# Differential attention: probabilities turned three steps behind their scores, the first query tile's rows finished in the head loop

**Trace summary.** One profiled execution on the slowest core, in us unless ns is written; L12 is line 12 of the kernel. 1 busy time (PEld: TensorE's weight loads), 2 busy tenths in 40 slices (PEclk: granted clock), 3 DMA queues, 4 the chain that ended last, 5 costly groups with the idle time before them and its releaser, 6 DMA issues.

```text
span 2286.6 us, 20144 instructions
## 1 busy us (share of the span) xinstructions
PE 2033.0 (89%) x7273; PEld 947.9 (41%) x7273; DVE 656.2 (29%) x1736; ACT 421.2 (18%) x875; POOL 592.7 (26%) x606
## 2 busy tenths in 40 slices
PE   5999999989889999999998788976879999878884
PEld 2663544444444444444443243433434444333331
DVE  4224220253372122221221253145441111111114
ACT  2210011330101121121121111143111122111111
POOL 2000000000003454554444100000024555455542
PEclk9999999999989999999999899988889999999997
DMA  9325322260427999999999755161448999999995
GB/s 321 145 70 193 113 73 74 74 220 10 169 88 262 363 420 418 411 405 396 391 389 395 294 189 230 55 214 69 163 190 320 396 396 406 371 419 410 408 384 208
DMA packets 136918, 601.41 MB, mean 263 GB/s; under 512 B 22990, under 2 KB 23801, under 8 KB 83760
## 3 DMA queue, kind: packets, MB, share of 16 engines
q0 software_dynamic: 86464, 478.13, 52.4%
q1 hardware_dynamic: 46992, 118.57, 14.1%
q10 hardware_dynamic: 3360, 3.37, 0.5%
HBM read 579.36 MB, written 61.34 MB: 280 GB/s over the span
## 4 chain that ended last, share of the span: by engine, by line
PE 71%; DMA 17%; DVE 7%; ACT 2%; issue 2%; POOL 1%; POOLq 0%; DVEq 0%; SPq 0%; ACTq 0%
PE ps L842 49%; DMA arena<-in_exp_w_up,arena 13%; PE ps L1125 10%; PE ps L1142 4%; PE ps L1245 3%; PE ps L869 3%; PE ps L849 2%; DMA arena<-y_rows 2%; DMA arena<-in_w_ada 1%; DMA arena<-in_da_w_in 1%; DVE arena L2366 1%; PE ps L1233 0%; POOL arena L2565 0%; ACT arena L1449 0%; ACT arena L1390 0%
## 5 line engine op out<-in xcount | busy, mean ns | idle before, releaser
L842 PE MATMUL ps<-arena 128*128 128x512 f32 (+4 forms) x3186 | 1304.9, 570 | 55.6 <-DMA arena<-in_hy_freq 13.6
L842 PEld LDWEIGHTS ps<-arena 128*128 128x128 f32 (+1 forms) x3186 | 606.5, 206 | 645.9 <-issue 577.2
L1125 PE MATMUL ps<-arena 128*64 128x512 f32 x1280 | 307.9, 637 | 69.7 <-DMA arena<-in_exp_w_up,arena 69.7
L2232 DVE SCALAR_TENSOR_TENSOR arena<-ps,arena 128x256 f32<-128x256 f32 x88 | 59.1, 671 | 628.0 <-ACT arena L1617 628.0
L2412 POOL DMA_INDIRECT arena<-in_exp_w_gate,arena x122 | 123.3, 1011 | 397.4 <-PE ps L1125 208.4
L2460 POOL DMA_DIRECT2D h_rows<-arena x6 | 3.2, 538 | 801.3 <-DVE arena L1772 801.3
L1125 PEld LDWEIGHTS ps<-arena 128*64 128x64 f32 x1280 | 104.2, 146 | 246.6 <-issue 246.6
L1449 ACT ACTIVATE arena<-ps 128x512 f32<-128x512 f32 (+3 forms) x185 | 98.7, 546 | 443.0 <-PE ps L842 262.9
L1617 ACT ACTIVATE arena<-ps 128x256 f32<-128x256 f32 x88 | 34.0, 387 | 659.2 <-PE ps L1125 352.9
L849 PE MATMUL ps<-arena 128*128 128x128 f32 x531 | 95.5, 296 | 63.8 <-DVE arena L2355 19.8
L2225 DVE COPY arena<-ps 128x512 f32<-128x512 f32 x88 | 60.9, 692 | 302.9 <-PE ps L842 167.3
(11 more groups left out here) (231 smaller groups left out, 943.1 us busy)
## 6 DMA issues: line engine op xcount, KB each, us to landing
arena<-in_w_ada SPq DMA_DIRECT2D x24, 2048.0 KB, 9.1
arena<-y_rows POOLq DMA_DIRECT2D x24, 1024.0 KB, 9.2
arena<-in_ab_w_in SPq DMA_DIRECT2D x9, 2048.0 KB, 9.2
y_rows<-arena POOLq DMA_DIRECT2D x3, 4096.0 KB, 20.3
arena<-in_da_w_in SPq DMA_DIRECT2D x6, 2048.0 KB, 20.8
arena<-in_ab_w_out SPq DMA_DIRECT2D x3, 2048.0 KB, 7.9
arena<-in_exp_w_gate SPq DMA_DIRECT2D x6, 1024.0 KB, 19.8
arena<-in_exp_w_up SPq DMA_DIRECT2D x6, 1024.0 KB, 21.8
```

Of the source, the lines that this page charges most:

```text
L842: mm = nc.tensor.matmul(dst, l, r, start=(i == 0), stop=(i == last))
L1125: mm = nc.tensor.matmul(dst[j * HALF_SLOTS:(j + 1) * HALF_SLOTS, :], x[:, c * P + j * HALF_SLOTS:c * P + (j + 1) * HALF_SLOTS], w[j][:, :, ...
L2232: V.scalar_tensor_tensor(out=act_chunks(act[:, i, :]), in0=pairs_of(ps[:, 2 + i, ED:2 * ED]), scalar=slot_w[:, v:v + 1], in1=pairs_of(gsil ...
```

**Starting point.**

- measured time, median of 3: 2288.55 us (2286.88 to 2291.18)
- profiled execution, own time: 2288.94 us
- its span: 2286.6 us
- TensorE busy: 2033.0 us (89%)
- VectorE / ScalarE busy: 656.2 us (29%) / 421.2 us (18%)
- chain that ended last: PE 71%, DMA 17%, DVE 7%, ACT 2%
- granted clock, 1520 to 1540 us (head loop): 0.91
- granted clock, 1600 to 1620 us (projection begins): 0.76

**Task.**

```python
def attend(q, k, v):
    s = jnp.einsum('bqhcd,bkhcd->bhcqk', q, k).astype(F32) * DA_HEAD_DIM ** -0.5
    p = jax.nn.softmax(s, axis=-1)
    a = p[:, :, 0] - lam_full * p[:, :, 1]
    return jnp.einsum('bhqk,bkhe->bqhe', a.astype(v.dtype), v)

def finish(o):
    B, L = o.shape[:2]
    o = rmsnorm(o, subln, eps=1e-5) * (1.0 - lambda_init)
    return o.reshape(B, L, DA_WIDTH) @ w_out
```

**Modification.** The lag goes from two steps to three. For the first query tile, VectorE's square sums come behind step 11's mixing and the scaling behind step 13's; ScalarE's square root comes in step 12; TensorE turns the rows in step 15, behind the broadcasts of that step. After the loop the first tile is projected at once, then the second tile's rows are turned and that tile is projected. The projection function takes one tile per call, in layer 0 too, with the same order of work there. The waits added to the overflow branch of GpSimd are inside a conditional that follows a flag.

```diff
-LAG = 2
+LAG = 3
...
+SUM_FIRST_AT, SCALE_FIRST_AT, TURN_FIRST_AT = 11, 13, 15
...
 # order of the PSUM banks
         o += bcast("1b") if n == BCAST_1B_AT else []
+        o += [("da_ot", 0), ("da_ot", 1)] if n == TURN_FIRST_AT else []
         if n >= LAG:
             o.append(("da_o", n - LAG))
-    o += [("da_ot", k) for k in range(4)]
-    o += [("out_1", k) for k in range(4)]
+    o += [("out_1", 0), ("out_1", 1), ("da_ot", 2), ("da_ot", 3), ("out_1", 2), ("out_1", 3)]
...
 # TensorE
+            def turn_rows(qt):
+                pe.wait_ge(o_rows, qt + 1)
+                for half in range(2):
+                    b, full = use("da_ot", 2 * qt + half)
+                    turns(b, [o_tok[:, qt, (4 * half + i) * P:(4 * half + i + 1) * P] for i in range(4)], full)
...
                     if n == BCAST_1B_AT:
                         bcast("1b")
+                    if n == TURN_FIRST_AT:
+                        turn_rows(0)
...
-                for qt in range(2):
-                    pe.wait_ge(o_rows, qt + 1)
-                    for half in range(2):
-                        b, full = use("da_ot", 2 * qt + half)
-                        turns(b, [o_tok[:, qt, (4 * half + i) * P:(4 * half + i + 1) * P] for i in range(4)], full)
-                for k in range(4):
+                for k in range(2):
                     ring.wait_read(pe, "da_ot", k)
+                out_projection(1, 0)
+                turn_rows(1)
+                for k in range(2, 4):
+                    ring.wait_read(pe, "da_ot", k)
+                out_projection(1, 1)
...
 # ScalarE
+            def o_deviation(qt):
+                act_e.wait_ge(o_var, qt + 1)
+                A_(ohs[:, qt, :], ohs[:, qt, :], ACT.Sqrt).then_inc(o_dev, 1)
+
+            def rows_turned(qt):
+                for half in range(2):
+                    evacuate("da_ot", 2 * qt + half, oT[:, 4 * half:4 * half + 4, qt * P:(qt + 1) * P], shape=4)
...
                 fill_out(FILL_DA.get(n, 0))
+                if n == SUM_FIRST_AT + 1:
+                    o_deviation(0)
                 if n == BCAST_1B_AT:
                     spread("1b")
+                if n == TURN_FIRST_AT:
+                    rows_turned(0)
...
 # VectorE
+            def square_sums(qt):
+                for m in range(DA_HEADS):
+                    ring.wait_read(dve, "da_o", qt * DA_HEADS + m)
+                o3 = o_tok[:, qt, :].rearrange("p (h d) -> p h d", h=DA_HEADS)
+                link(V.tensor_tensor(o_squares, o3, o3, ALU.mult))
+                link(V.tensor_reduce(ohs[:, qt, :], o_squares, AX_X, ALU.add))
+                V.tensor_scalar(ohs[:, qt, :], ohs[:, qt, :], 1.0 / P, 1e-5, ALU.mult, ALU.add).then_inc(o_var, 1)
+
+            def scale_rows(qt):
+                dve.wait_ge(o_dev, qt + 1)
+                o3 = o_tok[:, qt, :].rearrange("p (h d) -> p h d", h=DA_HEADS)
+                link(V.reciprocal(ohs[:, qt, :], ohs[:, qt, :]))
+                link(V.tensor_tensor(o3, o3, ohs[:, qt, :].unsqueeze(2).broadcast_to([P, DA_HEADS, P]), ALU.mult))
+                V.tensor_tensor(o3, o3, subln.unsqueeze(1).broadcast_to([P, DA_HEADS, P]), ALU.mult).then_inc(o_rows, 1)
...
                 if n:
                     mix(n - 1)
+                if n == SUM_FIRST_AT:
+                    square_sums(0)
+                    link(V.tensor_scalar(subln, subln, 1.0 - LAMBDA_INIT, None, ALU.mult))
+                if n == SCALE_FIRST_AT:
+                    scale_rows(0)
```

More of the change, by code:

```diff
@@ L1047, in retention, with out_projection @@
                         turns(b, [ret_row[:, t % 2, i * P:(i + 1) * P] for i in range(2)], full)
-            def out_projection(layer):
+            def out_projection(layer, t):
                 stage, n0 = f"out_{layer}", first[f"out_{layer}"]
@@ L1053, in out_projection @@
                     wait_dense(pe, n0 + n)
-                for t in range(NT if layer == 0 else 2):
-                    for half in range(2):
[L1056 to L1067, removed]
+                for half in range(2):
+                    b, full = use(stage, 2 * t + half)
+                    pairs = []
+                    for c in range(chunks):
+                        if layer == 0:
+                            left = catR[:, c, tile_cols(t)] if c < 8 else catH[:, c - 8, tile_cols(t)]
+                        else:
+                            left = oT[:, c, tile_cols(t)]
+                        w = dense_slot(n0 + c // 4, D)[:, c % 4, half * 512:(half + 1) * 512]
+                        pairs.append((left, w))
+                    products(b, pairs, full)
+            def turn_rows(qt):
[3 more added lines that the diff above has]
+                    turns(b, [o_tok[:, qt, (4 * half + i) * P:(4 * half + i + 1) * P] for i in range(4)], full)
             def attention():
@@ L1108, in attention @@
                                              for kt in range(NT)], full)
-                for qt in range(2):
-                    pe.wait_ge(o_rows, qt + 1)
-                    for half in range(2):
-                        b, full = use("da_ot", 2 * qt + half)
-                        turns(b, [o_tok[:, qt, (4 * half + i) * P:(4 * half + i + 1) * P] for i in range(4)], full)
-                for k in range(4):
-                    ring.wait_read(pe, "da_ot", k)
+                for k in range(2):
+                    ring.wait_read(pe, "da_ot", k)
+                out_projection(1, 0)
[3 more added lines that the diff above has]
+                out_projection(1, 1)
             def gate_up(dst, left, u, signal):
@@ L1357, in _ @@
                 ring.wait_read(pe, "ret_turn", n)
-            out_projection(0)
+            for t in range(NT):
+                out_projection(0, t)
+                if t:
+                    norm("0b", t - 1)
             norm("0b", NT - 1)
@@ L1363, in _ @@
             attention()
-            out_projection(1)
             for j in range(2):
@@ L1670, in _ @@
                 fill_out(FILL_DA.get(n, 0))
+                if n == SUM_FIRST_AT + 1:
+                    o_deviation(0)
                 if n == BCAST_1B_AT:
                     spread("1b")
+                if n == TURN_FIRST_AT:
+                    rows_turned(0)
                 if m >= 0:
                     evacuate("da_o", m, o_tok[:, m // DA_HEADS, (m % DA_HEADS) * P:(m % DA_HEADS + 1) * P], width=P)
[L1675 to L1680, removed]
+            o_deviation(1)
+            rows_turned(1)
             for j in range(2):
@@ L2373, in _ @@
                     diagonals("1b")
[L2374 to L2387, removed]
+            square_sums(1)
+            scale_rows(1)
             for k in range(len(bcast_uses("1a"))):
@@ L2426, in overflow_pool @@
                 nb = LT[l][1]
+                pool.wait_ge(E["y_full", l], len(UNITS[l]))
+                pool.wait_ge(late_full, (1, 3)[l])
+                for part in range(2):
+                    pool.wait_ge(late_in[0][part], (32, 64)[l])
+                if l:
+                    for part in range(2):
+                        pool.wait_ge(late_in[1][part], 32)
                 def one(e):
@@ L2453, in overflow_pool @@
                             .then_inc(M["xg", l], 16)
+                pool.wait_ge(M["xg", l], NE * nb * 16 + LATE_TILES[l] * 64)
             def experts_phase(l):
```

**Predicted.** The prediction took the kernel, where the change acts, as bound by a loop between engines, not TensorE's work; loop about -15.5 us and tail -6.6 sum to -22 us, or 2266.5 us, range 2257 to 2276.

**Effect.** Change in run time: -1.3%.

The kernel after the change takes 2260.66 us (median of 4, 2258.83 to 2263.02), against 2289.86 us before: 29.2 us less by the medians. The ratio estimated from the runs is 0.9867 with a 95% interval of 0.9856 to 0.9879, which is 28 to 33 us. The forecast was 2266.5 us with a range of 2257 to 2276.

A forecast was written before the change was run, and what follows sets the result against it.

The forecast's parts named there:

- The waits in the loop: Head loop: seven later waits of TensorE for VectorE's mixing, 14.5 us, shrink to about 2 with three steps of lag.
- The clock in the loop: Head loop: shorter gaps keep TensorE's clock up, taken as 3 us over the loop.
- The tail: Behind the loop: 7.8 us saved, less evacuation 1.5, tail step 0.7 and row work 1, plus 2 for clock: -6.6 us.
- The root in the loop: Head loop: root costs ScalarE two table loads, row work costs VectorE 5.5 us; 1 us of it charged to the path.
- What comes behind: After the projection: all shifts as it is, since the expert loads start from the projection's end.

**Why the prediction was right, and which of its terms were too small.**

The main cause of the gain is that TensorE no longer waits for mixed probabilities: seven waits of together 14.5 us are gone, and the clock that had fallen behind them stays up. With the lag of three steps put into the kernel before and nothing else, it took 2266.91 us, 22.6 less than the 2289.49 beside it. With the first query tile's rows moved ahead and the lag left at two steps it took 2275.96 us, 13.5 less. Both together took 2260.66 us, 29.2 less than 2289.86.

- **The waits in the loop.** The forecast took seven waits of together 14.5 us and expected 2 us to stay, since VectorE has about 3.3 us of work per head. All seven went: TensorE's waits for the mixing fell from 19.8 us in eight to 4.5 us in one, the filling of the pipeline. VectorE's share of the work was no limit: it needs 6.0 us for two heads, and TensorE itself 9.1 for two heads and a fill. The score maps of the third item also moved into the opening wait, about 2 us that the sum had left out (the maps of one item take 2.08 us at the clock there).
- **The clock in the loop: the term that was sized too small.** The forecast gave 3 us to it, from one fill group of 3.63 us and one of 4.35. From the first fill to the sixth the kernel before takes 62.5 us, with the lag alone 45.9; five waits of 2.17 us make 10.9 of these 16.6, and of the other 5.7 about 5 are products that run faster, by the durations of the groups. From the sixth fill group on another 2.1 us come back with the lag alone (a fill group of 4.85 us and score maps of 2.02, for 3.63 and 1.13), so that the term is about 7 us for the 3 forecast. The cause was isolated: two unneeded products ahead of each of these waits, in the kernel before, took this stretch to 57.1 us although every head was turned just as late in its pair, and the granted clock from 0.91 to 1.00. From the first turned head to the broadcasts it took 82.3 us for 89.7, and the kernel 2285.17 us for 2290.08, with 10 us more work. The gap alone is not the whole condition: with the same products put where TensorE did not wait, the five gaps stayed at 2.26 us and the clock was 0.97. A mean of 0.91 is a mix of TensorE's two levels, 1.2 and 2.4 GHz: it fell to the lower one for a while behind four of the five gaps of 2.2 us that lie between the fills. The Trainium skill, in "TensorE: Matmul & The Clock Gate", section "A second HAM failure mode: psum-queue depth-cycling", tells of a kernel in which TensorE idles briefly between groups, often enough that the clock swings between its two levels; this trace agrees, with 0.91 with the gaps and 1.00 with work in them.
- **The tail.** The forecast had 7.8 us of waits going behind the loop, 2 us of clock, and 1.5 us lost for the second evacuation. The waits went (6.08 and 0.67 us for scaled rows, 0.98 ahead of the projection). The evacuation costs 0.8 us. The clock again gave more: the projection's products took 29.9 us before and 13.7 and 13.8 after, the two turns 3.9 and 2.1, together 4.2 us. The granted clock was 0.77 in the first 10 us of the projection before, and 1.00 throughout it after. With the rows moved ahead and the lag left at two steps the stretch from the broadcasts to the projection's end fell from 52.8 to 41.4 us.
- **The root in the loop: the term that was sized too small on the other side.** The forecast charged 1 us for the row work on VectorE and the table loads on ScalarE together. The root and its loads cost 3.3 us: from the start of the sixth fill to the broadcasts the kernel after takes 18.3 us, and with the root alone left out of it 15.0; with the lag alone it takes 15.1. ScalarE loads a table (1.28 us) for the root and one (1.28) to go back to the exponential, the copy that TensorE needs comes later, TensorE stops 2.1 for 0.5 us, and part of what follows runs at the lower clock (three groups in 5.6 for 4.0 us). VectorE's 5.5 us of row work cost nothing measurable. With two steps of lag the same root cost nothing at all (89.6 us for 89.7), since TensorE, which waited for VectorE there, came to that fill later: ScalarE stood 1.7 us waiting for it before it could make the copy. This is the larger part of why the two changes bring 36.1 us apart and 29.2 together. From the first turned head to the projection's end they bring 23.4 and 11.6 us apart and 30.4 together, 4.6 less: 3.3 us of it is the root, 0.9 are the products of the broadcasts (6.57 us, for 5.69 with the rows moved and two steps of lag), and 0.3 the first fill group. The other 2.3 us of the whole times lie outside this stretch, are within what the runs scatter, and are not explained. "Table sets: the hidden batching unit" on the page "ScalarE: Activation LUTs" of the Trainium skill has the rule to do all exponentials first and then all roots; the trace agrees in that breaking it brings two more loads of 1.28 us. Beyond that the runs show that their price depends on what waits behind them.
- **What comes behind.** That everything after the projection would shift as it is held: 651.9 and 651.5 us to the end. That the two are so close is partly luck, as with the lag alone, the rows alone or the added products it was 646.5 to 650.8 us, with nothing changed there.

The forecast of 22 us was 7 us short by the medians, and 8 by the stretches of the profiles (30.4 us). The clock is the largest piece: about 4 us more than forecast in the loop (7 for 3) and 2.2 behind it (4.2 for 2). The waits gave 2 us more, the third item's maps about 2, and the evacuation 0.7. Against this the root took 2.3 more than the charge of 1 us, and the broadcasts 0.9. The mechanism was right, and the time lies inside the stated range, but the misses partly cancel, which is luck. The step that missed is the size of the clock's term, read from a single pair of fill groups and not from all of the loop; it measured 7 us.

**What to carry to other kernels.**

When TensorE waits a little in every round of a loop, count beside the waits what the products between them cost over their fastest time: here that was about half as much again (7 us beside waits of 14.5). A lag of one step more costs latency at the tail (here one more wait of 0.75 us for a copy), and is worth it where a second engine sits between two steps of TensorE; work that was hidden in those waits, such as a table switch, comes to the surface once they are gone, so two gains measured apart need not add up.

**What the runs showed of the hardware.**

- Gaps of 2.2 us in every 13 went with a granted clock of 0.91, and products whose results nobody reads, put into these gaps, made the clock 1.00 and the kernel 4.9 us faster.
- Even added products that fell where TensorE did not wait cost 5.0 us between the first and the sixth fill for 8.6 us of work; all the fill groups took 3.63 us there, and the granted clock was 0.97 with the gaps still 2.26 us long.
- Two table loads and a root on ScalarE cost nothing with two steps of lag and 3.3 us with three. The instruction behind a load of 1.28 us starts within 0.02 us of its end (1547.43, then 1548.72).
